# Reordering delta-rule norm and attention steps in the schedule of a two-block hybrid model, and lifting two PSUM bank restrictions

## The edit

In each layer of the first block, `att` of pair 1 moves behind the gate projection `mz 2`, `sm` of pair 1 behind `gdn_o 1`, and `gdn_n 1` with `parts` c and a comes ahead of `pt` of pair 1. Since PE does nothing in `att` of pair 1, `sm` and `parts`, its own order differs only in the place of `gdn_n 1`. Attention scores of pair 3 in the first block may now use all eight banks, and so may the norm product of the recurrence while the accumulators are closed.

```diff
@@ -177,9 +177,10 @@
         out += [("gdn_u", l, 0), ("att", m, 0), ("sm", m, 0), proj("mz", 1), ("gdn_o", l, 0), rots[3], rots[4], ("gdn_u", l, 1), ("pt", m, 0)]
-        out += [("sc", m, 1), ("gdn_w", l), ("att", m, 1), ("gdn_n", l, 0), ("sm", m, 1), proj("mz", 2), ("pv", m, 0), ("gdn_o", l, 1)]
-        out += [("pt", m, 1), ("att", m, 2), ("gdn_n", l, 1), ("pv", m, 1), ("sm", m, 2), ("parts", f"h{l}", "c", "a"), ("parts", f"h{l}", ("b", 0))]
-        out += [proj("mz", 3), ("pt", m, 2), ("att", m, 3), ("pv", m, 2), ("sm", m, 3), ("parts", f"h{l}", ("b", 1))]
+        out += [("sc", m, 1), ("gdn_w", l), ("gdn_n", l, 0), proj("mz", 2), ("att", m, 1), ("pv", m, 0), ("gdn_o", l, 1), ("sm", m, 1)]
+        out += [("gdn_n", l, 1), ("parts", f"h{l}", "c", "a")]
+        out += [("pt", m, 1), ("att", m, 2), ("pv", m, 1), ("sm", m, 2), ("parts", f"h{l}", ("b", 0)), proj("mz", 3)]
+        out += [("pt", m, 2), ("att", m, 3), ("pv", m, 2), ("sm", m, 3), ("parts", f"h{l}", ("b", 1))]
         o = ("outp", f"h{l}", 16)
@@ -1115,7 +1116,7 @@
-                banks = [group(("sc", name, hp, f), among=range(4) if hp >= (2 if name == "x" else 3) else None) for f in range(2)]
+                banks = [group(("sc", name, hp, f), among=range(4) if name == "x" and hp >= 2 else None) for f in range(2)]
@@ -1489,7 +1490,7 @@
                     pe.wait_ge(*at(("hosq", n, g)))
-                    b = group(("hon", n, g), among=range(4))
+                    b = group(("hon", n, g))
```

## What the kernel has to compute

```python
o_a = gated_delta_rule(q, k, v, g, beta)
o_a = rmsnorm(o_a, gdn_out_norm).reshape(B, S, GDN_WIDTH).astype(dt) * jax.nn.silu(gz)
...
o_b = causal_block_attention(qf.transpose(0, 2, 1, 3), kf.transpose(0, 2, 1, 3),
                             vm.transpose(0, 2, 1, 3)).astype(dt) * jax.nn.silu(mz)
...
mixed = jnp.concatenate([o_a, o_b, o_c], axis=-1)
return x + mixed @ w_out
```

```python
o = hgrn2_recurrence(...)
main = merge_heads(rms_norm(o, hgrn_o_gain[l])) * jax.nn.silu(g_raw.astype(jnp.float32))
```

## Baseline

| | |
|---|---|
| time, median of 3 runs | 1585.36 us (1585.04 to 1586.33) |
| profiled execution, its own time | 1585.04 us |
| its span in the profile | 1583.3 us |
| PE busy | 1533.6 us (97%) |
| DVE busy | 1106.9 us (70%) |
| ACT busy | 894.0 us (56%) |
| DMA queue 1 | 251.07 MB, 50.1% of 16 engines' span |
| chain that ended last, by engine | PE 82%, DVE 9%, ACT 5%, DMA 1% |

### Profiler output for the unedited kernel

One profiled execution on the slowest core, in us unless ns is written; L12 is line 12 of the kernel. 1 busy time (PEld: TensorE's weight loads), 2 busy tenths in 40 slices (PEclk: granted clock), 3 DMA queues, 4 the chain that ended last, 5 costly groups with the idle time before them and its releaser, 6 DMA issues.

```text
span 1583.3 us, 25885 instructions
## 1 busy us (share of the span) xinstructions
PE 1533.6 (97%) x10678; PEld 1345.9 (85%) x10678; DVE 1106.9 (70%) x1759; ACT 894.0 (56%) x1431; POOL 70.7 (4%) x59
## 2 busy tenths in 40 slices
PE   7999999999999999999999999999999999899999
PEld 7999887989878788889887888888888888678887
DVE  6887775798774867666767676667667657676665
ACT  5986564696573645446466444446454457564442
POOL 0113000022100000000000000000000010000000
PEclk9999999999999999999999999999999999999999
DMA  7634235644324665556434666545655553155552
GB/s 242 186 99 149 83 116 156 186 122 129 105 81 147 213 215 184 185 184 189 135 108 134 192 193 194 192 138 158 212 186 186 186 165 130 54 186 186 187 189 102
DMA packets 203622, 252.73 MB, mean 160 GB/s; under 512 B 17136, under 2 KB 183280, under 8 KB 203376
## 3 DMA queue, kind: packets, MB, share of 16 engines
q1 hardware_dynamic: 203504, 251.07, 50.1%
HBM read 250.00 MB, written 1.05 MB: 159 GB/s over the span
## 4 chain that ended last, share of the span: by engine, by line
PE 82%; DVE 9%; ACT 5%; DMA 1%; issue 1%; SPq 1%; POOL 0%; DVEq 0%; ACTq 0%; POOLq 0%
PE bank L803 81%; DVE weights_rest L2110 3%; ACT arena L1538 3%; ACT weights_high L1538 1%; DMA ring<-in_w_in 1%; PE bank L1187 1%; DVE xT L2512 1%; DVE weights_rest_more L2110 1%; DVE arena L2267 0%; DVE small L2440 0%; PE bank L862 0%; ACT L1533 0%; SPq L735 0%; ACT L1538 0%; DVE arena_parts L2214 0%
## 5 line engine op out<-in xcount | busy, mean ns | idle before, releaser
L803 PE MATMUL bank<-xT,weights_high 128*128 128x256 f32 (+2 forms) x3152 | 685.7, 329 | 8.5 <-DVE weights_rest L2110 4.0
L2110 DVE TENSOR_TENSOR weights_rest<-ring,weights_high 128x1024 fp32r<-128x1024 f32 (+2 forms) x410 | 482.1, 1221 | 227.5 <-ACT weights_high L1538 226.0
L803 PEld LDWEIGHTS bank<-xT,weights_high 128*128 128x128 f32 (+1 forms) x3152 | 504.6, 188 | 47.6 <-DVE weights_rest L2110 6.5
L1538 ACT ACTIVATE weights_high<-ring 128x1024 fp32r<-128x1024 f32 (+2 forms) x410 | 399.1, 1025 | 222.8 <-PE bank L803 205.5
L803 PE MATMUL bank<-xT,weights_rest 128*128 128x256 f32 (+1 forms) x1912 | 404.4, 279 | 0.0
L803 PEld LDWEIGHTS bank<-xT,weights_rest 128*128 128x128 f32 (+1 forms) x1912 | 318.4, 188 | 20.5
L1538 ACT ACTIVATE arena<-bank 128x512 f32<-128x512 f32 (+5 forms) x236 | 112.2, 501 | 146.3 <-PE bank L803 138.4
L803 PE MATMUL bank<-arena 128*64 128x64 f32 (+5 forms) x2064 | 133.5, 251 | 6.1 <-ACT arena L1538 5.1
L1538 ACT ACTIVATE arena<-arena 128x256 f32<-128x256 f32 (+2 forms) x130 | 74.2, 571 | 115.3 <-DVE arena L2620 111.6
L803 PEld LDWEIGHTS bank<-arena 128*64 128x64 f32 (+2 forms) x2064 | 112.9, 151 | 26.9 <-issue 11.9
L803 PE MATMUL bank<-weights_high,arena_parts 128*128 128x512 f32 (+1 forms) x416 | 113.5, 376 | 2.4 <-DVE arena L2468 2.4
(11 more groups left out here) (189 smaller groups left out, 1555.8 us busy)
## 6 DMA issues: line engine op xcount, KB each, us to landing
ring<-in_w_in SPq DMA_DIRECT2D x36, 1024.0 KB, 5.4
ring<-in_ffn_w_gate SPq DMA_DIRECT2D x71, 512.0 KB, 4.0
ring<-in_ffn_w_up SPq DMA_DIRECT2D x71, 512.0 KB, 5.1
ring<-in_ffn_w_down SPq DMA_DIRECT2D x34, 1024.0 KB, 4.9
ring<-in_w_out SPq DMA_DIRECT2D x22, 1024.0 KB, 4.9
ring<-in_w_in_a SPq DMA_DIRECT2D x11, 1024.0 KB, 5.3
ring_more<-in_ffn_w_down SPq DMA_DIRECT2D x10, 1024.0 KB, 5.0
ring_more<-in_ffn_w_gate SPq DMA_DIRECT2D x17, 512.0 KB, 4.0
```

Source lines behind the costliest of these rows:

```text
L803: return eng.matmul(o, a, b, start=first, stop=last)
L1538: return eng.activation(dst, src, func, **kw_)
L2110: TTs(rest_slot(b)[:, part], raw_slot(b)[:, part], high_slot(key)[:, part].bitcast(F32), ALU.subtract).then_inc(*dv.mark(("rest", key, z)))
```

## On the chip

The edit cost 0.73% of the run time.

The changed kernel takes 1598.1 us (median of 4 runs, 1596.32 to 1599.02) against 1585.84 us beside it: a ratio of 1.0073, 95% interval 1.0056 to 1.0089, so 0.56 to 0.89% slower. The span of the profiled execution grows from 1583.3 to 1594.4 us. Executions of the changed kernel differ more than those of the kernel before: 27 of them lie between 1593.07 and 1601.27 us, with a median of 1597.37.

The account below looks back on a forecast made before the run. TensorE was taken to bound both attention stretches. New idle time of 6.6 us plus about 1 us more per layer made 8.6 us; less 4.2 us given back, banks zero, +4.4 us: 1589.8 us, range 1584.5 to 1594.5.

Parts of the forecast that it names:

- The step on the late softmax: Ahead of pair 1's transposes: square, table load, four exponentials and a scaling leave TensorE about 3.3 us newly idle per layer.
- The step that failed: Both attention stretches: no work is added or removed, so only idle times were priced, with no term for slower work.
- The step on what is given back: TensorE's old waits in both attention stretches, 4.7 us: about 4.2 us vanish, with parts made earlier and TensorE late.
- The step on the value product of pair 1: Value product of pair 1 waits about 1 us more per layer, as ScalarE first does norm and mixed-part copies.
- the predicted 8.6 us: Both layers' loss before anything is given back: 6.6 us of new idle time plus about 1 us more per layer.
- The banks: Freeing pair 3's score banks and the recurrence norm may help a little or make output accumulators wait; counted as zero.

## Looking back

### Why the prediction was wrong

It forecast a kernel slower by 4.4 us (1589.8 us, at most 1594.5); it was 12.3 us slower (1598.1 against 1585.84 us). Direction and place were right, the size was not.

**Main cause.** The exponentials of head pair 1 were put on ScalarE behind the square of the second delta-rule output, so TensorE ran dry ahead of that pair's transposes, and then its clock fell to half. Moving this softmax alone made the kernel 11.8 us slower (1597.98 against 1586.18 us), as much as the whole change within the noise; freeing the banks alone gave 1586.02 us against 1585.85.

The path can be added up from the starts of TensorE's steps in layer 1, in us, each column a kernel. The last is the changed kernel with the norm product ahead of the transposes computed three times instead of once, so that the wait there is filled with work:

| from, to | before | changed | with the wait filled |
|---|---|---|---|
| delta-rule output to its next step | 3.13 | 3.98 | 3.97 |
| norm product to transposes of pair 1 | 0.96 | 2.91 | 2.92 |
| transposes to scores of pair 2 | 0.65 | 2.02 | 1.60 |
| scores of pair 2 to transposes of pair 2 | 9.47 | 12.22 | 9.80 |
| sum | 14.21 | 21.13 | 18.29 |
| transposes of pair 2 to output projection | 8.56 | 7.21 | 7.21 |

(In the kernel before, the norm product stands among the scores; its 0.96 us is taken from there and given its own line.) The changed kernel loses 6.9 us and gets 1.35 back; layer 0 has 6.9 and 1.24. Together 6.9 + 6.9 - 1.35 - 1.24 = 11.2, and the spans differ by 11.1. That the two agree so closely is partly chance: outside these stretches the traces differ by up to 1 us either way, and that nearly cancels.

**The step on the late softmax: right, its size with some luck.** It said that the transposes would have to wait for square, table load, four exponentials and a scaling, about 3.3 us of idle time per layer. The trace has 0.69 + 1.79 + 0.68 = 3.16 us, with the load at 1.28 us. Two errors nearly cancel in this: it priced the chain from the start of the square to the second half of the transposes at 4.2 us, and it took 4.67 (458.42 to 463.09); and it took the norm product, which fills part of the gap, for 0.4 us, where TensorE was busy with it for 1.12. The Trainium skill (ScalarE: Activation LUTs, What ACT_TABLE_LOAD costs) has 1283 ns for the load and about 2.66 us for a switch with its drain. The first agrees; the second doesn't show here, where the exponential starts 1.31 us after the square's end (459.02 to 460.33), and the measurement decides. With the maxima put back early and the exponentials left late, the kernel took 1595.38 us, 2.7 us less than the changed kernel and not clear of the spread, and the waits stayed (0.69, 1.78 and 0.42 us): ScalarE's order is what counts, not VectorE's.

**The step that failed: all durations were taken at full clock.** The prediction priced the idle time and left the work behind it as it was. In fact the granted clock, 1.00 until then, read 0.50 from 463 to 469 us and from 203.5 to 209.5 us, and the scores of pair 2 with the value product of pair 1 took 6.72 us instead of 2.73 + 1.50. The kernel whose wait was filled with two useless repeats of the norm product shows it: its clock stayed at 1.00 in both attention stretches, its path is 21.13 - 18.29 = 2.8 us shorter in layer 1 and 2.65 us in layer 0, and its time was 1591.47 us, 5.3 us over before instead of 12.3. So about half of the loss was the clock: 5.5 of 11.2 us in the traces, 7.0 of 12.3 by the medians. With the clock kept, the 1591.47 us lie inside the range of the forecast (1584.5 to 1594.5). The Trainium skill (TensorE: Matmul & The Clock Gate, Part 1: The HAM clock gate) says that "the default state is throttled, and activity releases the throttle", and that there are two states, 1.2 and 2.4 GHz. The trace agrees: 0.50 and 1.00 are the levels that these stretches show, and the fall came at the end of the waits.

**The step on what is given back: too large.** It expected 4.2 of 4.7 us of old waits to vanish because the parts of the mixed branches come earlier and TensorE runs late. Only the waits for ScalarE of 1.1 and 1.2 us ahead of the value product of pair 2 vanished, 2.6 us with what hangs on them (1.35 and 1.24), and they vanished as well with only the softmax moved and the parts left in place, so the earlier parts were not what it took. The one of 2.4 us ahead of layer 1's output projection stayed at 2.3. In the changed kernel (start, us, instruction, idle before it):

```profile
482.52 0.69 DVE L2469 TENSOR_TENSOR arena<-bank,arena 128x512 f32<-128x512 f32 x1
483.43 1.16 PE L804 MATMUL bank<-weights_high,arena_parts 128*128 128x512 f32 x4 [2.30 <-DVE small L2446]
```

The projection takes four accumulator banks and must wait for their readers. The row names the last maximum of pair 3 (L2446, until 482.49), but VectorE's last read of a bank ahead of 483.43 is the gated product of pair 2 in the first row, which is also what the profile names for this wait in the kernel before. It stands behind the masks and maxima of pair 3, and these need the scores that TensorE has only just made, however late all of it runs.

**The step on the value product of pair 1: the wait is real, its size was wrong.** The prediction added a wait of 1 us per layer for ScalarE's copies, which stand behind the norm and the parts. In the changed kernel it was absent, as TensorE took longer over the scores ahead of it at half clock; in the kernel with the filled wait, at full clock, it is 0.20 us. With the softmax put back and only the norm and parts early, ScalarE's copies came so late that TensorE waited 2.54 us here, the clock fell to 0.54, and the kernel took 1593.38 us, 7.2 us more than before. I had expected -1 to +5 us and a full clock of that kernel: the same oversight once more. So that the losses add up near the predicted 8.6 us at full clock (4.1 and 4.3 us with the wait filled) is luck in part: the 2 us of this term were 0.4, and 1.8 us that no term named took their place.

**The banks: right,** counted as zero and measured as zero (ratio 1.0003, 0.9994 to 1.0013).

What stays open: the filled path is still 18.29 - 14.21 = 4.1 us longer than before, of which 1.57 us is idle time (0.69, 0.68, 0.20) and 1.7 us the repeats (2.84 - 1.12); the remaining 0.8 us were not taken apart, nor was the 1.0 us that remains in the same way in layer 0. Open too is what decides whether a wait lowers the clock: waits of equal length did and did not, as the last section shows.

### What to carry to other kernels

When the profile shows TensorE nearly always busy at full clock, a new wait on it costs its length and can also cost the work behind it at half speed: here 3.2 us of idle time cost 6.9, and 2.8 of these were the clock. Before moving a step in a shared order, look at what each engine must finish ahead of it: a softmax that is needed by the next matmuls should not stand on ScalarE behind the square of a product that TensorE has not even started. And when a loss is larger than the waits, read the granted clock in stretches of a few microseconds; busy shares don't show it.

### What the runs showed of the hardware

Waits of the same length did not always lower the clock. Ahead of layer 1's output projection seven kernels were traced, with one execution each, and TensorE waited between 2.26 and 2.72 us there. In three of them the granted clock fell behind this wait (2.26 us with only the banks freed, 2.30 with the wait ahead of the transposes filled, 2.72 with only the softmax moved); in four it stayed at 1.00 (2.43 us in the kernel before, and 2.30 three times, the changed kernel among them). Each row gives the stretch, its length, busy time of PE, PEld, DVE, ACT, POOL, then the granted clock. The kernel before, whose wait ended at 473.30, and the one with only the banks freed, whose wait ended at 472.59:

```profile
474.00:480.00 6.00, 6.00 (x29) 4.92 (x28) 4.10 (x6) 3.56 (x5) 0.00 (x0) 1.00 0.01 3
```

```profile
470.00:476.00 6.00, 3.74 (x13) 2.87 (x13) 5.60 (x14) 5.99 (x13) 0.00 (x0) 0.81 0.01 3
476.00:480.00 4.00, 4.00 (x17) 3.26 (x16) 1.57 (x2) 0.11 (x2) 0.00 (x0) 0.86 0.00 0
```

The changed kernel and the one with the filled wait, both behind 2.30 us:

```profile
485.00:489.00 4.00, 4.00 (x20) 3.28 (x19) 3.37 (x4) 1.90 (x3) 0.00 (x0) 1.00 0.00 0
```

```profile
479.00:483.00 4.00, 4.00 (x12) 3.10 (x11) 3.83 (x5) 2.35 (x3) 0.00 (x0) 0.57 0.00 0
```

In the two of these that fell, a group of four 128x512 products took 1.91 us, against 1.08 in the kernel before. A wait of 2.7 us at about 265 to 271 us, which all seven kernels have, lowered the clock in five of the traces and left it at 1.00 in two. In the trace of the kernel before, the clock even fell without a wait: PE counts as busy in every microsecond, sixteen small products of 2.00 us in all end at 88.2, and then:

```profile
88.00:89.00 1.00, 1.00 (x9) 0.91 (x8) 1.00 (x3) 1.00 (x1) 0.00 (x0) 1.00 0.99 304
90.00:91.00 1.00, 1.00 (x6) 1.00 (x6) 0.33 (x1) 1.00 (x3) 0.74 (x1) 0.50 0.81 280
```

No other trace shows a fall there. Such falls go with the differences between executions of one kernel. Of 27 executions of the changed kernel the five slowest (1600.0 to 1601.27 us) have a mean granted clock of 0.991 to 0.993, the five fastest (1593.07 to 1594.54 us) one of 0.994 to 0.996. An estimate from these figures: 0.004 less of mean clock over 1597 us is 6.4 us of full-speed work, about what separates the two groups. No run shows that the clock is the only source.
